# Another order of the woven work in two mixers, an earlier second half at the lead-in, and new tables of dummy matmuls

### What is the reference?

```python
def reference(x, ...):
    x = first_block(x, ...)          # ffn, hybrid_mixer (attention + rwkv7_time_mix), ffn, rms_norm
    return second_block(x, ...)

def hybrid_layer(x, pos, ...):       # twice in second_block
    x = x + 0.5 * swiglu_2(rmsnorm(x, ffn1_norm), ffn1_w_gate, ffn1_w_up, ffn1_w_down)
    h = rmsnorm(x, mix_norm) @ w_in
    (a_q, a_k, a_v, b_q, b_k, b_v, i_q, i_k, i_w, c_q, c_kv, c_kr) = split_columns(h)
    o_a = chunk_relpos_attention(...)   # 6 heads
    o_b = dsa_attention(...)            # 5 heads, keys picked by the index scores
    o_c = mla_attention(...)            # 5 heads, from low-rank latents
    x = x + jnp.concatenate([o_a, o_b, o_c], axis=-1) @ w_out
    return x + 0.5 * swiglu_2(rmsnorm(x, ffn2_norm), ffn2_w_gate, ffn2_w_up, ffn2_w_down)
```

### What was edited?

In the first mixer the last gate tile comes behind the last streams of the recurrence (in the plan of weights and in the dense chain), and the dense chain's pause is 2.0 and not 3.0. In the second mixer the generators are taken in turn by together, with at most six attention units under way, and not by woven; the PACE entries for its steps go. The second half of the lead-in is transposed after step 3 and not after step 5, in every stage but the first. BLANKS is a new table: 677 dummies where there were 509 (267 for 245 in the first mixer, 26 as before in stage 4, and 192 in each second mixer, where the first had 120 and the second 118).

```diff
-            out += gate[0] + gate[1] + kvr[0] + [("mix1", "up", 0, 2048)] + kvr[1] + gate[2] + kvr[2] + gate[3] + kvr[3]
+            out += gate[0] + gate[1] + kvr[0] + [("mix1", "up", 0, 2048)] + kvr[1] + gate[2] + kvr[2] + kvr[3] + gate[3]
...
 PACE = {
-    "turn_iq": (("pe", 0.45), ("act", 0.6)), "turn_ik": (("pe", 0.15), ("act", 0.4)), "ix_score": (("pe", 0.4), ("act", 0.55)),
...
-    "ix_mask": (("dve", 0.7),), "brope": (("dve", 1.9),), "qrope": (("dve", 1.4),), "u_norm": (("dve", 0.7),),
...
 BLANKS = {
-    ('turn_x', 1, 0, 0): 6, ('proj', 1, 'qkv', 1, 0): 5, ('proj', 1, 'gate', 0, 0): 14,
...
-    ('wo', 1, 2, 1, 0): 2, ('proj', 4, 'gh', 0, 0): 26, ('turn_x', 5, 0, 0): 6, ('ix_score', 5, 0, 0): 2,
-    ('latent_up', 5, 'uq', 0, 0): 20, ('latent_up', 5, 'ukv', 0, 0): 16, ('proj', 5, 'in2', 3, 4): 17,
-    ('proj', 5, 'in2', 4, 4): 9, ('turn_out', 5, 4): 6, ('wout2', 5, 2, 0, 0): 11, ('turn_out', 5, 2): 8,
-    ('wout2', 5, 1, 0, 0): 11, ('wout2', 5, 0, 0, 0): 12, ('wout2', 5, 0, 1, 0): 2, ('turn_x', 8, 0, 0): 6,
...
+    ('turn_x', 1, 0, 0): 6, ('turn_x', 1, 1, 0): 8, ('proj', 1, 'qkv', 1, 0): 5, ('proj', 1, 'gate', 0, 0): 14,
...
+    ('wo', 1, 2, 0, 0): 5, ('wo', 1, 2, 1, 0): 2, ('proj', 4, 'gh', 0, 0): 26, ('turn_x', 5, 0, 0): 6,
+    ('turn_x', 5, 1, 0): 9, ('turn_iq', 5): 19, ('proj', 5, 'in2', 2, 4): 9, ('lat_turn', 5, 0, 0): 13,
+    ('latent_up', 5, 'ukv', 0, 0): 18, ('proj', 5, 'in2', 3, 0): 38, ('turn_c', 5, 0): 4,
+    ('u_turn', 5, 'c', 0, 0): 4, ('turn_b', 5, 0): 11, ('u_out', 5, 'a', 0, 0): 7, ('wout2', 5, 2, 0, 0): 10,
+    ('u_out', 5, 'a', 4, 1): 14, ('turn_out', 5, 2): 8, ('wout2', 5, 1, 0, 0): 9, ('wout2', 5, 0, 0, 0): 11,
...
-            if lead and (k, tt) == (5, 0):
+            if lead and (k, tt) == (3 if s else 5, 0):
                 self.turn_half(s, 1)
                 self.feed()
...
             yield from streams(2)
+            yield from streams(3)
             yield from self.gate(s, 3)
-            yield from streams(3)
...
-        self.woven(dense(), 3.0, *(group(g) for g in range(8)))
+        self.woven(dense(), 2.0, *(group(g) for g in range(8)))
...
+        def units():
+            while "c" not in made:
+                yield 1
+            yield from staggered((unit(kind, h, tt, n) for kind, n in (("c", 5), ("b", 5), ("a", 6))
+                                  for tt in range(2) for h in range(n)), 6)
...
-        units = [unit(kind, h, tt, n) for kind, n in (("c", 5), ("b", 5), ("a", 6)) for tt in range(2) for h in range(n)]
-        self.woven(products(), 0.5, index(), latent(), sparse(), near(), *units)
+        together(products(), index(), latent(), sparse(), near(), units())
```

### Where does the old version spend its time?

How to read it: one execution, slowest core, us unless ns; L and a number is a source line. 1 busy time by engine, 2 the same in 40 slices (tenths; PEclk the granted TensorE clock), 3 DMA queues, 4 the chain that set the end, 5 groups by cost and what they waited for, 6 DMA issues and landing times.

```text
span 1930.9 us, 31579 instructions
## 1 busy us (share of the span) xinstructions
PE 1907.5 (99%) x12957; PEld 1633.8 (85%) x12957; DVE 1198.3 (62%) x2463; ACT 1011.2 (52%) x2044; POOL 92.0 (5%) x187
## 2 busy tenths in 40 slices
PE   8999999999999999999999999999999999999998
PEld 7888888988888888888888987888888888978887
DVE  5576555756655566666766745667566767545665
ACT  5565555423322555545655565556455655745554
POOL 0000001111211000010001000000000000000000
PEclk9999999999999999999999998999999999989999
DMA  6555442222202455625562332556355632324553
GB/s 234 196 220 204 170 151 97 89 73 70 92 29 73 186 188 205 239 108 179 211 219 104 120 110 96 188 177 259 113 187 201 240 117 102 137 110 156 184 187 117
DMA packets 42719, 296.16 MB, mean 153 GB/s; under 512 B 4832, under 2 KB 4960, under 8 KB 10576
## 3 DMA queue, kind: packets, MB, share of 16 engines
q1 hardware_dynamic: 41184, 288.32, 42.0%
q0 software_dynamic: 1392, 5.83, 0.8%
HBM read 293.08 MB, written 1.05 MB: 152 GB/s over the span
## 4 chain that ended last, share of the span: by engine, by line
PE 95%; DVE 2%; ACT 1%; issue 1%; POOL 1%; DMA 0%; SPq 0%; POOLq 0%; DVEq 0%; ACTq 0%
PE PS L1508 21%; PE PS L1450 16%; PE PS L1452 15%; PE PS L1451 15%; PE PS L1510 11%; PE PS L1459 3%; PE PS L1947 1%; PE PS L1742 1%; PE PS L1723 1%; PE PS L1735 1%; PE PS L1485 1%; PE PS L1859 1%; PE PS L1936 1%; PE PS L1639 1%; PE PS L1903 1%
## 5 line engine op out<-in xcount | busy, mean ns | idle before, releaser
L2335 DVE TENSOR_TENSOR wlo<-raw,whi 128x512 fp32r<-128x512 f32 (+4 forms) x780 | 616.1, 834 | 199.7 <-ACT whi L1984 193.9
L1508 PE MATMUL PS<-xhl,whi 128*128 128x512 f32 x1728 | 613.2, 399 | 0.0
L1984 ACT ACTIVATE whi<-raw 128x512 fp32r<-128x512 f32 (+4 forms) x780 | 534.5, 740 | 139.4 <-PE PS L1452 137.0
L1510 PE MATMUL PS<-xhl,wlo 128*128 128x256 f32 x1728 | 484.9, 281 | 0.0
L1508 PEld LDWEIGHTS PS<-xhl,whi 128*128 128x128 f32 x1728 | 324.7, 188 | 79.3
L1510 PEld LDWEIGHTS PS<-xhl,wlo 128*128 128x128 f32 x1728 | 326.3, 189 | 2.1
L1450 PE MATMUL PS<-whi,yh 128*128 128x512 f32 (+2 forms) x580 | 228.8, 394 | 0.3 <-DVE wlo L2335 0.2
L1452 PE MATMUL PS<-whi,yl 128*128 128x512 f32 (+2 forms) x580 | 225.0, 388 | 0.0
L1451 PE MATMUL PS<-wlo,yh 128*128 128x512 f32 (+2 forms) x580 | 224.8, 388 | 0.0
L2420 DVE TENSOR_TENSOR arena<-arena,PS 128x256 f32<-128x256 f32 x216 | 90.4, 419 | 159.2 <-ACT arena L2054 159.2
L1450 PE MATMUL PS<-whi,xhl 128*128 128x512 f32 (+4 forms) x480 | 189.0, 394 | 0.1
(11 more groups left out here) (269 smaller groups left out, 2567.2 us busy)
## 6 DMA issues: line engine op xcount, KB each, us to landing
raw<-wall SPq DMA_DIRECT2D x249, 1024.0 KB, 4.9
raw<-wall SPq DMA_DIRECT2D x12, 768.0 KB, 4.3
raw<-wall SPq DMA_DIRECT2D x8, 968.0 KB, 4.8
raw<-wall SPq DMA_DIRECT2D x4, 896.0 KB, 4.5
arena<-ebias POOLq DMA_DIRECT2D x2, 768.0 KB, 4.7
raw<-wall SPq DMA_DIRECT2D x2, 720.0 KB, 4.0
raw<-wall SPq DMA_DIRECT2D x2, 640.0 KB, 3.8
X<-x SPq DMA_DIRECT2D x2, 512.0 KB, 6.0
```

The lines of the kernel that those rows point to most:

```text
L1508: e.matmul(b, hi[:, c0:c0 + 128], xhl[:, k, :, :].rearrange("p a t -> p (a t)"), start=(k == 0), stop=False, skip_group_check=True)
L1510: p = e.matmul(b[:, 0:256], lo[:, c0:c0 + 128], xh[:, k, :], start=False, stop=(k == 7), skip_group_check=True)
L1984: e.activation(whi[slot_of(i)][:, c].bitcast(F32R), raw[i % 3][:, c], copy).then_inc(*M.sig("whi", ("split", i, q)))
L2335: e.tensor_tensor(wlo[slot_of(i)][:, c], raw[i % 3][:, c], whi[slot_of(i)][:, c].bitcast(F32), ALU.subtract).then_inc(*M.sig("wlo", *[("ha ...
```

### How long did it take before?

| | |
|---|---|
| median of 3 executions | 1930.53 us (1930.53 to 1932.74) |
| the profiled execution's own time | 1932.74 us |
| its span | 1930.9 us |
| TensorE busy | 1907.5 us (99%) |
| VectorE busy | 1198.3 us (62%) |
| ScalarE busy | 1011.2 us (52%) |
| dummy matmuls (line 1459) | 509, 75.9 us |
| granted TensorE clock, mean | 0.994 |

### What happened to the run time?

Slower: a run takes 1.6% more time than it did.

The changed kernel takes 1963.03 us (median of 4, 1957.16 to 1966.44) and the one before 1930.65 us: 1.0156 times as long, 95% interval 1.0138 to 1.0175. The profiled execution of the changed kernel took 1965.11 us at a mean granted clock of 0.992; its span is 1963.3 us, 32.4 us more than that of before.

The account below looks back on a forecast made before the run. The prediction took TensorE to set the time and priced the new order by waits and dummies: +8 us, +8 us and about 0 sum to +16, shaded to +14, so 1944 us, range 1929 to 1962 us.

Parts of the forecast that it names:

- the lead-in: Second half's transposes, two steps earlier, wait about 1.0 us for their scaled input, nothing given back; eight lead-ins: +8 us.
- the second mixers: Second mixer's order: 64 more dummies, +7.7 us a layer, against at most 4.8 us regained; half taken: +4 us a layer, +8 us.
- the first mixer: 14 dummies more besides the lead-in's 8, +1.7 us, against 3.0 us of idle from 500 to 565 us: about 0.
- The fastest case: New orders close 3.0 us idle, both slow-clock stretches, half the lead-in's loss: about 1924 us; chance of faster 0.18.

### Why the prediction had the direction right and the size wrong

The forecast was 1944 us, 1929 to 1962; the kernel takes 1963.03 us, 32.4 us more than before instead of 14. Three terms were summed: the lead-in, the second mixers, and the first mixer.

**The lead-in: right.** The step was that the second half's transposes, moved two steps ahead, would wait about 1.0 us for their scaled input (its own figures, 1028.76 less 1027.92 us, give 0.84) and give nothing back, 8 us in eight stages. Each stage lost 0.7 to 1.2 us but stage 4, which lost 0.1: about 6.8 us. In the changed kernel the transposes of stage 2 start after an idle of 0.70 us that ends with ScalarE's scaling, and those of stage 5 after nine dummies.

**The second mixers: right in size, by a guess in the middle.** The step was that 64 more dummies each, less half of the idle and the slow clock that they could cover, cost 4 us a layer, 8 us. With both second mixers put back as they were, and the lead-in left, the kernel took 1954.90 us, 8.1 us less; the stages shortened by 4.5 and 5.1 us. In the first of them dummies are busy for 25.27 us where they were for 17.45, TensorE's idle fell from 2.65 to 0.94 us, and the clock rose from 0.97 to 1.00. Dummies less idle make 6.1 us, and with the whole of the clock (0.03 of 168.9 us) 1.0 us: the 4.5 us lie between. The other order of the steps and the new dummies were not tried apart there, so what each costs isn't shown.

**The first mixer: the step that failed.** It was priced by its 14 further dummies, 1.7 us, against 3.0 us of idle, hence about 0; the shorter pause, the gate tile's place and a fall of the clock there had no term. It costs 16.7 us beside its lead-in by the length of the stage, and with the whole of it put back the kernel took 1948.88 us, 14.1 us less. A dummy count prices what a wait is filled with; it doesn't tell when the work behind the waits gets done, nor at which clock. In the new recurrence dummies are busy for only 5.7 us more and TensorE sits idle for about as long (5.3 and 5.1 us), and the stretch is 16.7 us longer all the same. The fastest case that the prediction named, 1924 us, doesn't follow from its terms either: 3.0 and 2 x 7.0 us gained against 4 us lost at the lead-in make about 1918 us. No run came near it.

**The main cause is the shorter pause of the dense chain.** Without any dummies before the recurrence's steps, so that no table can mask it, the new order took 1971.36 us, the new order with the pause of before 1957.17 us, and the order of before 1954.37 us. So of 17.0 us the pause makes 14.2 by medians (11 by the ratios, 1.0195 less 1.0136, whose intervals stay apart). The gate tile's place makes 2.8 us beside it; there the intervals overlap, so its share isn't settled, nor was it tried without dummies at the short pause. What the pause changes is when the projections run. It lets them go ahead of the recurrence's steps in the list that TensorE executes in order: in the first 90 us they take 51.4 us of TensorE and not 41.8, and the first group of the recurrence ends at 437.6 us and not at 426.2. This delay isn't simply carried to the end, as the third group ends 3.3 us sooner than before. The loss comes later, when the projections are used up: from 515 to 565 us there are none (6.1 us before), TensorE has only the groups' small matmuls and a few dummies, and the clock falls; that the one brings the other is argued from their times. The fourth group ends 20.1 us later, the last 16.9 us later, and the stage's end follows it at the same distance of 31.8 us.

**Why undoing one part alone misled.** With the pause alone put back the kernel took 1973.63 us, and with the gate tile alone put back 1968.60 us, both slower than the changed kernel. The dummies stand before named steps, and a table suits the waits of one order only: at the old pause the new dummies cost 16.5 us (1973.63 against 1957.17 us without them), on the whole old order 9.9 us (1964.23 against 1954.37), while on the order that they belong to they save 8.3 us (1963.03 against 1971.36). The gate tile's old place at the short pause has no such partner without dummies, so for it this is argued.

**The slow clock carries a part of the cost.** In the recurrence the granted clock was 1.00 before; in the changed kernel it is 0.50, the lower of the two levels (1.2 GHz), from 524 to 545 us and from 606 to 616 us, 30.5 us in all. Before it first fell, TensorE did matmuls of 64 rows and waited 1.2 us for VectorE. Thirteen executions of the changed kernel differ in time with their mean clock, from 1957.16 us at 0.998 to 1966.44 us at 0.991: about 1.3 us for each thousandth, where a thousandth of the time is 2.0 us. With the first mixer as before the kernel ran at 0.999 to 1.000 and took 1948.72 to 1949.05 us. So of the 14.1 us about 8 remain where both have nearly the full clock, and about 6 go with the slow clock. Adding 48 dummies, 28 of which held the clock at 1.00 from 515 to 565 us, gave no gain (1965.14 us), as the dummies take time too: at a mean clock of 0.997 that kernel took 1965.43 and 1965.94 us, and the changed kernel 1957.80 and 1957.87. Without dummies, too, the short pause has the lower clock, 0.91 over 342 us where the old pause has 0.97 over 326 us, and TensorE is idle for less, 20.9 and 22.7 us. How much of the pause's 14.2 us is the clock and how much the order of the steps was not separated by a run. The Trainium skill (TensorE: Matmul & The Clock Gate, section HAM oscillation — how this bites in real kernels) counts half of a slow stretch as lost. By that, an estimate, the 30.5 us at half clock would cost 15 us; between the thirteen executions about two thirds of what it counts show as time (1.3 of 2.0 us).

### What carries over to other kernels?

When steady work and a chain of dependent steps are executed by one engine in a fixed order, the pace of the steady work is a cost of its own: read in windows how much of it runs in each stretch, at which clock, and when each link of the chain ends, before and after. The first and the last link are not enough: here a delay of 11.5 us at the first was gone by the third, and the loss arose behind it. Filler tuned to one order is part of that order; take it out of both kernels before comparing parts of an order, or undoing one part alone may show a loss that belongs to the filler. A count of dummies came near in the second mixers here, with half of what they cover taken off, and missed wholly where the order of the other work changed the clock and the ends of the chain.

### What did the runs show of the hardware?

Between executions of one kernel the time followed the mean granted clock: 1957.16 us at 0.998, 1966.44 us at 0.991, that is 9.3 us where 0.007 of the time is 13.7 us. Dummies bought the clock back, but not the time: 28 more at 516 to 525 us held it at 1.00 from 515 to 565 us, where it had averaged 0.80, and moved the end of the work there by 2.9 us, their own time included. Twenty more at 598 to 603 us did not keep it from 0.50 at 606 to 616 us.
